# The last 32 tokens leave the expert-up product: their experts' rows are gathered and dotted during the value stage

**Profiler page.** One profiled execution on the slowest core, in us unless ns is written; L12 is line 12 of the kernel. 1 busy time (PEld: TensorE's weight loads), 2 busy tenths in 40 slices (PEclk: granted clock), 3 DMA queues, 4 the chain that ended last, 5 costly groups with the idle time before them and its releaser, 6 DMA issues.

```text
span 3571.2 us, 57777 instructions
## 1 busy us (share of the span) xinstructions
PE 3549.4 (99%) x19216; PEld 3156.1 (88%) x19216; DVE 2381.7 (67%) x4004; ACT 1978.1 (55%) x2933; POOL 1036.8 (29%) x557
## 2 busy tenths in 40 slices
PE   9999999999999999999999999999999999999998
PEld 8888999999998888888888889999999988888887
DVE  6766688885555665666687665888755556656666
ACT  5674555556665444444556755555666654444443
POOL 1000038888870000000011000488888700000000
PEclk9999999999999999999999999999999999999999
DMA  8765667778787777777667555677788777777774
GB/s 312 248 218 200 224 204 224 230 225 227 220 229 282 251 251 256 254 252 251 234 234 247 199 202 211 219 228 226 227 222 227 226 281 251 255 255 252 251 254 177
DMA packets 294648, 842.40 MB, mean 236 GB/s; under 512 B 98833, under 2 KB 198673, under 8 KB 210193
## 3 DMA queue, kind: packets, MB, share of 16 engines
q1 hardware_dynamic: 183952, 807.30, 65.0%
q0 software_dynamic: 73728, 0.29, 3.9%
q10 hardware_dynamic: 36864, 33.57, 2.8%
HBM read 771.57 MB, written 69.47 MB: 236 GB/s over the span
## 4 chain that ended last, share of the span: by engine, by line
PE 96%; DVE 2%; ACT 1%; issue 0%; POOL 0%; DMA 0%; DVEq 0%; SPq 0%; ACTq 0%
PE bank L490 27%; PE bank L492 14%; PE bank L742 12%; PE bank L744 12%; PE bank L743 12%; PE bank L505 5%; PE bank L507 5%; PE bank L506 5%; PE bank L533 1%; PE bank L546 1%; PE bank L562 1%; ACT scr L835 0%; PE bank L711 0%; PE bank L518 0%; ACT hi L806 0%
## 5 line engine op out<-in xcount | busy, mean ns | idle before, releaser
L1181 DVE TENSOR_TENSOR lo<-raw,hi 128x1024 fp32r<-128x1024 f32 x1284 | 1578.4, 1231 | 924.8 <-ACT hi L806 914.0
L806 ACT ACTIVATE hi<-raw 128x1024 fp32r<-128x1024 f32 x1284 | 1353.0, 1055 | 1232.0 <-PE bank L744 683.1
L1147 POOL DMA_INDIRECT gates_scratch<-sel,slots x512 | 974.6, 1903 | 720.7 <-issue 437.0
L490 PE MATMUL bank<-xhl,hi 128*128 128x512 f32 x4480 | 1084.5, 380 | 0.0
L490 PEld LDWEIGHTS bank<-xhl,hi 128*128 128x128 f32 x4480 | 796.4, 190 | 80.8
L742 PE MATMUL bank<-hi,xhl 128*128 128x512 f32 x2016 | 765.5, 380 | 1.0 <-DVE xhl L1699 1.0
L743 PE MATMUL bank<-lo,xhl 128*128 128x512 f32 x2016 | 765.2, 380 | 0.0
L744 PE MATMUL bank<-hi,xhl 128*128 128x512 f32 x2016 | 765.1, 380 | 0.0
L492 PEld LDWEIGHTS bank<-xhl,lo 128*128 128x128 f32 x4480 | 610.0, 191 | 37.0
L492 PE MATMUL bank<-xhl,lo 128*128 128x256 f32 x4480 | 613.9, 275 | 0.0
L742 PEld LDWEIGHTS bank<-hi,xhl 128*128 128x128 f32 x2016 | 382.0, 189 | 55.1 <-DVE lo L1181 2.1
(11 more groups left out here) (177 smaller groups left out, 2169.8 us busy)
## 6 DMA issues: line engine op xcount, KB each, us to landing
raw<-u_t SPq DMA_DIRECT2D x256, 1024.0 KB, 5.0
raw<-v_t SPq DMA_DIRECT2D x256, 1024.0 KB, 4.8
raw<-w_in SPq DMA_DIRECT2D x76, 1024.0 KB, 6.6
gates_scratch<-arena SPq DMA_DIRECT2D x32, 1024.0 KB, 8.5
raw<-w_out SPq DMA_DIRECT2D x32, 1024.0 KB, 4.9
raw<-wq SPq DMA_DIRECT2D x32, 1024.0 KB, 4.9
gelu_scratch<-gelu_out ACTq DMA_DIRECT2D x256, 128.0 KB
scr<-gelu_scratch SPq DMA_DIRECT2D x256, 128.0 KB, 4.6
```

The source lines that it names most:

```text
L490: pe.matmul(acc[:], w, xhl[:, c, :, :].rearrange("p a (b t) -> p a t b", b=NB), start=(c == 0), stop=False)
L806: act.activation(to[:], half, ACT.Copy).then_inc(hi_done, 1)
L1147: pool.indirect_dma_start(out=gate_dram[layer].rearrange("i p t -> (i p t)").unsqueeze(1), out_offset=bass.IndirectOffsetOnAxis(ap=slots[: ...
L1181: dve.tensor_tensor(wide_lo[v][:], half, wide_hi[v][:].bitcast(F32), ALU.subtract).then_inc(lo_done, 1)
```

**Old kernel.**

- median of 3 runs: 3573.68 us (3573.12 to 3574.45)
- profiled execution, span from the first to the last instruction: 3571.2 us
- profiled execution's own time beyond that span: not listed apart; the median of the runs is 2.5 us above the span
- TensorE busy: 3549.4 us (99%)
- VectorE busy: 2381.7 us (67%)
- ScalarE busy: 1978.1 us (55%)
- GpSimd busy: 1036.8 us (29%)
- DMA: 842.40 MB, mean 236 GB/s
- chain that ended last: TensorE 96%, of it the up stage's lines L490 27% and L492 14%, the value stage's L742 to L744 12% each

**Reference program.**

```python
def peer_ffn(x, wq, sub_keys, u, v):
    q = einsum('bld,dk->blk', x, wq)                # 8 heads x 2 halves x 128
    s = einsum('blhpc,hpnc->blhpn', q, sub_keys)    # scores of 128 + 128 keys per head
    s1, i1 = top_k(s[..., 0, :], 16); s2, i2 = top_k(s[..., 1, :], 16)
    top_s, pos = top_k(s1[..., :, None] + s2[..., None, :], 16)   # of 16 x 16 pairs
    eidx = take_along_axis(i1 * 128 + i2, pos)      # 128 experts of each token
    g = softmax(top_s, -1)
    # for each token t and each of its 128 experts k:
    h = einsum('td,tkd->tk', x, u[eidx])
    a = g * gelu(h)
    return einsum('tk,tkd->td', a, v[eidx])
```

**Change tried.** The dense up stage keeps 224 of the 256 tokens. The last 32 (tokens 96 to 127 of the second block) are computed from fetched rows, four experts of a token at a time, one on each quarter of the 128 partitions.

- `both_parts` takes a width: 448 and 224 columns instead of 512 and 256. Gelu tile, gate tile and their product are 224 wide; the 32 last columns of the stationary operands of the value stage are set to zero once.
- The routing is spread: the first of eight still takes 16 halves, the others 24 each.
- For each pair of heads SP writes slots and weights of the second block to DRAM and reads them back by quarters (`bounce` with 4 transfers, `repack` with 8). It also copies the 32 rows of x to the four quarters (`spread_rows`), behind the second load of the up stage.
- GpSimd scatters the first block as before (128 transfers) and the other 96 tokens of the second from the quarters (96 transfers). Then it fetches 32 times 128 rows of u and 32 times 128 rows of v, 1 MiB each, into a ring of three buffers; the fetch of one waits for the dot of the third before it.
- In the value stage VectorE makes 64 dots, at the halves 18k//5: 32 multiply-and-sum over 2048 columns, then ScalarE's gelu, then 32 scaled additions to `y_sum`.
- `y_sum` is split, and before the last body TensorE adds the four quarters to the PSUM banks of the second block with eight products by a fold matrix. The splits of halves 4 to 7 of the last body wait for that.
- The semaphores of the PEER block are shared by both layers, with counts that go on; loops of ScalarE and VectorE that held no dot or routing are written out where they now do.

```diff
+N_GATHERED = 32
+T_DENSE = L - N_GATHERED
+QUARTERS = P // N_GATHERED
+N_DOTS = NSEL // QUARTERS
+RING = 3
+def route_steps(n):
+    begin = 0 if n == 0 else 2 * BODY + (n - 1) * 3 * BODY
+    return [begin + (t if n == 0 else 3 * t // 2) for t in range(2 * BODY)]
+ROUTE_AT = {step: (n, t) for n in range(PH) for t, step in enumerate(route_steps(n))}
+DOT_IN_V_AT = {18 * k // 5: k for k in range(2 * N_DOTS)}
+HIDDEN_AT = {at for at, s in DOT_IN_V_AT.items() if s == N_DOTS - 1}.pop() + 1
+BOUNCE_AT = {(route_steps(2 * hp + 1)[15] + 3) // 2 + NRAW: hp for hp in range(PH // 2)}
...
+                    def spread_rows():
+                        sp.wait_ge(x_ready, layer + 1)
+                        for q in range(QUARTERS):
+                            sp.dma_start(x_rows[q * N_GATHERED:(q + 1) * N_GATHERED, :], x[P - N_GATHERED:P, NB - 1, :]).then_inc(x_rows_in, 16)
+                    def bounce(hp):
+                        sp.wait_ge(routed, pairs_before + NB * (hp + 1))
+                        for h in range(2):
+                            k = (2 * hp + h) * PK
+                            part = slice(h * PER_PAIR // 2, (h + 1) * PER_PAIR // 2)
+                            for src, dst in ((slots[:, NB - 1, k:k + PK], slots_dram[layer]), (sel[:, 2, NB - 1, k:k + PK], weights_dram[layer])):
+                                sp.dma_start(dst[hp, :, :, part].rearrange("q t k -> t q k"), by_quarter(src)).then_inc(bounced[hp], 16)
...
+                    for i in range(N_U // BODY):
+                        for j in range(NRAW):
+                            load(tiles(u_t), AT_U, i, j)
+                            if (i, j) == (0, 1):
+                                spread_rows()
+                            if i * NRAW + j in BOUNCE_AT:
+                                bounce(BOUNCE_AT[i * NRAW + j])
+                            if i * NRAW + j - 1 in BOUNCE_AT:
+                                repack(BOUNCE_AT[i * NRAW + j - 1])
...
-                    def both_parts(acc, wh, wl, chunks):
+                    def both_parts(acc, wh, wl, chunks, width=L):
                         for c, w in zip(chunks, wh):
-                            pe.matmul(acc[:], w, xhl[:, c, :, :].rearrange("p a (b t) -> p a t b", b=NB), start=(c == 0), stop=False)
+                            pe.matmul(acc[:, 0:2 * width], w, xhl[:, c, :, 0:width].rearrange("p a (b t) -> p a t b", b=NB),
+                                      start=(c == 0), stop=False)
                         for c, w in zip(chunks, wl):
-                            last = pe.matmul(acc[:, L:2 * L], w, xh[:, c, :].rearrange("p (b t) -> p t b", b=NB), start=False,
+                            last = pe.matmul(acc[:, width:2 * width], w, xh[:, c, 0:width].rearrange("p (b t) -> p t b", b=NB), start=False,
                                              stop=(c == DC - 1))
...
+                    pe.wait_ge(fold_rounded, 1)
+                    pe.wait_ge(y_hi_done, layer + 1)
+                    pe.wait_ge(y_lo_done, layer + 1)
+                    for q in range(D // W):
+                        pe.matmul(bank[4 + q][:], fold_r[:], y_hi[:, q * W:(q + 1) * W], start=False, stop=False)
+                        last = pe.matmul(bank[4 + q][:], fold_r[:], y_lo[:, q * W:(q + 1) * W], start=False, stop=False)
+                    last.then_inc(folded, 1)
...
                         elif ahead < BODY:
+                            act.wait_ge(folded, layer + 1)
                             split_hi(AT_V, i, ahead, first=True, to=wide_hi[ahead])
...
+                    def gelu_of_dots():
+                        act.wait_ge(dotted, layer * 2 * N_DOTS + N_DOTS)
+                        act.activation(dots[:], dots[:], ACT.Gelu).then_inc(dots_gelu, 1)
+                        act.activation(small[:, 48:49], lay_b[:, 2:3], ACT.Sqrt)
...
+                    def gather(s):
+                        u_side, g = s < N_DOTS, s % N_DOTS
+                        table = (u_rows if u_side else v_rows)[layer]
+                        pool.wait_ge(rows_found, layer * PH // 2 + g // PER_PAIR + 1)
+                        if s >= RING or layer:
+                            pool.wait_ge(dotted, layer * 2 * N_DOTS + max(s - RING + 1, 0))
+                        pool.indirect_dma_start(out=rows_in[s % RING], out_offset=None, in_=table,
+                                                in_offset=bass.IndirectOffsetOnAxis(ap=rows_q[:, g:g + 1], axis=0),
+                                                bounds_check=NE - 1).then_inc(gathered[s % RING], 16)
...
+                    def dot(s):
+                        dve.wait_ge(gathered[s % RING], 16 * (layer * len(range(s % RING, 2 * N_DOTS, RING)) + s // RING + 1))
+                        rows, g = rows_in[s % RING], s % N_DOTS
+                        if s < N_DOTS:
+                            dve.tensor_tensor_reduce(out=rows, in0=rows, in1=x_rows, scale=1.0, scalar=0.0, op0=ALU.mult, op1=ALU.add,
+                                                     accum_out=dots[:, g:g + 1]).then_inc(dotted, 1)
+                        elif g == 0:
+                            dve.tensor_scalar(y_sum, rows, dots[:, 0:1], None, ALU.mult).then_inc(dotted, 1)
+                        else:
+                            dve.wait_ge(dotted, layer * 2 * N_DOTS + s)
+                            dve.scalar_tensor_tensor(out=y_sum, in0=rows, scalar=dots[:, g:g + 1], in1=y_sum, op0=ALU.mult,
+                                                     op1=ALU.add).then_inc(dotted, 1)
...
                                 split_lo(AT_V, i, ahead, v=ahead)
+                            if at == HIDDEN_AT + 3:
+                                weigh_dots()
+                            if at in DOT_IN_V_AT:
+                                dot(DOT_IN_V_AT[at])
+                            if at == N_V - 2 * BODY + 5:
+                                dve.wait_ge(y_hi_done, layer + 1)
+                                dve.tensor_tensor(y_lo[:], y_sum, y_hi[:].bitcast(F32), ALU.subtract).then_inc(y_lo_done, 1)
```

More of the change, by code:

```diff
@@ L180, in build @@
         sel_t = sb("sel_t", [P, 3, L])
-        gelu_out = [sb(f"gelu_out{i}", [P, L]) for i in range(2)]
+        gelu_out = [sb(f"gelu_out{i}", [P, T_DENSE]) for i in range(2)]
         slots = sb("slots", [P, NB, NSEL], U32)
@@ new lines, in repack @@
+                    def repack(hp):
+                        sp.wait_ge(bounced[hp], 16 * 4 * (layer + 1))
+                        for src, dst in ((slots_dram[layer], slots_q), (weights_dram[layer], weights_q)):
+                            for q in range(QUARTERS):
+                                rows = dst[q * N_GATHERED:(q + 1) * N_GATHERED, hp, :, :]
+                                sp.dma_start(rows, src[hp, q].rearrange("(g t) k -> t g k", t=N_GATHERED)).then_inc(repacked[hp], 16)
+                    for i in range(N_U // BODY):
[7 more added lines that the diff above has]
+                                repack(BOUNCE_AT[i * NRAW + j - 1])
@@ new lines, in scatter_second @@
+                    def scatter_second(h):
+                        hp = h // 2
+                        if h % 2 == 0:
+                            pool.wait_ge(repacked[hp], 16 * 2 * QUARTERS * (layer + 1))
+                        if h or layer:
+                            pool.wait_ge(scattered[1], (layer * PH + h) * N_SCATTER_Q)
+                        for g in range(QUARTERS - 1):
+                            for k in range(h % 2 * PER_PAIR // 2, (h % 2 + 1) * PER_PAIR // 2):
+                                add_one(1, slots_q[:, hp, g, k:k + 1], weights_q[:, hp, g, k:k + 1])
@@ L1158, in _ @@
+                    scatter_second(4)
+                    scatter_first(6)
+                    scatter_second(5)
+                    scatter_first(7)
+                    scatter_second(6)
+                    scatter_second(7)
+                    for s in range(2 * N_DOTS):
+                        gather(s)
                     if layer + 1 < DEPTH:
@@ L1564, in _ @@
                     split_lo(AT_U, 0, NSPLIT - 1)
+                    own(scaled["all"])
+                    dve.sem_inc(x_ready, 1)
                     def step_ahead(i, j, last=False):
@@ L1705, in _ @@
                         own(mark(dve.tensor_scalar(token[:, 1:2], token[:, 0:1], float(P), None, ALU.add)))
-                    for n in range(NB * N_GROUP):
-                        route_pair(n)
-                    with dve.Fori(NB * PH, 4 * quarter - 1) as i:
-                        for j in range(BODY):
-                            step_ahead(i, j)
-                    for j in range(BODY):
-                        if j == BODY - 3:
+                    routing = None
+                    for at in range(4 * quarter * BODY):
+                        i, j = at // BODY, at % BODY
+                        last = i == 4 * quarter - 1
+                        if last and j == BODY - 3:
                             product(0, 0, first=True)
```

(20 more changed lines are left out.)

213 lines of the change are left out of this document (136 added, 77 removed).

**After the run.** Run time went down by 2.4%.

The changed kernel takes 3486.83 us (median of 4 runs, 3486.67 to 3488.73) against 3573.94 (3573.12 to 3574.45): a ratio of 0.9759, with a 95% interval from 0.9745 to 0.9772. The profiled execution's span is 3484.6 us, 86.6 less than before.

What follows compares the result with a forecast made beforehand. TensorE, busy 99% of the span, was taken as the bound. From 3571.2 us, -111 + 1.3 + 22 + 4 gave 3487.5; adding 2.5 for the median gave 3490 us, range 3455 to 3540.

Steps and rivals of the forecast that it cites:

- High products: Up stage: 448 columns instead of 512 save 27.3 ns a product, 111 us taken in all.
- Low products: Up stage: weight loads hold each product to 0.11 us, so 224 columns instead of 256 give nothing.
- Rival A: Up stage: low products follow their columns, 73 us less, 3417 us; chance 0.07.
- rival C: Up stage: products under 256 columns fall to the plain f32 rate, 310 us more, 3800 us; chance 0.10.
- deciding point of 0.131 us: Up stage: time of a low product from which the slower rival's case holds, 83 us over 4096 products.
- Fold and last body: Value stage: eight more matmuls per layer cost 3.5 us, 2.2 us of last-body waits go; net +1.3 us.
- Dots: Value stage, VectorE: 2.27 us each; those in odd halves delay TensorE 0.42 us, 52 of them, 22 us.
- price of lateness: Value stage: a low part of the gates 0.26 us late costs TensorE 0.48 us, so 0.22 more.
- Transfers: Value stage: gathers raise traffic from 255 to 347 GB/s; no time taken for it.
- Other engines: Up stage: short transfers and row copies ahead of loads cost 0 to 8 us, 3 taken.
- gelu of the dots: Half-way through the value stage: ScalarE's stop and table load cost about 0.5 us a layer, 1 us.
- The scatters: Up stage: 224 of them at 2.24 us end near 990 us, before the stage ends near 1062.

Runs made afterwards that it cites:

- the three runs: Changed kernel with 3840 of 4096 low products on 112 streamed columns, on 64 weight columns, or on both: 3486.23, 3438.63 and 3403.11 us.
- the odd run: Changed kernel with all 128 dots of both layers in odd halves of the value bodies: 3505.06 us, ratio 0.9808.
- the run with both cut: Changed kernel with 64 weight columns and 112 streamed columns in 3840 of 4096 low products: 3403.11 us.
- the last run: Changed kernel with dots in even halves from the 13th on, token-row copies later and first three gathers paced: 3468.81 us, ratio 0.9706.

**Why the prediction was right, and where its steps missed.**

3490 us were forecast, 3487 measured.

- **High products.** 27.3 ns each were forecast, 24.9 measured (1.73 to 1.53 us for eight): 102 us and not 111. Inside a group the starts lie 0.189 us apart, as interpolated from the earlier trace rows; the first step of a group takes 0.205, which the columns' slope couldn't show. The term was too large by 9 us, but most of that came back in the low products.
- **Low products.** "Nothing" was nearly right: 0.89 to 0.88 us for eight, by TensorE's starts some 6 us over all of them. It is all in the first step of a group, 0.096 us where the others take 0.112, as much shorter as the first step of a high group is longer. Taken together the two kinds gave 109 us where 111 were forecast. Their bound, read from two loads 0.11 us apart, is the one that the three runs show. Rival A, 3417 us, is out; so is rival C, whose deciding point of 0.131 us wasn't neared.
- **Fold and last body.** The eight products a layer are there, and behind the fold the value stage has no step of TensorE over 0.4 us, where the kernel before had three, the first of them in the earlier trace rows: as forecast. Without the change's fold, those waits are back in the run of the narrower products alone.
- **Dots.** 2.27 us each were forecast, 2.28 measured for the kind of the timeline above; a scaled add takes 2.35 where 2.36 less an overlap was forecast. A dot in an odd half was to cost 0.42 us and cost 0.37, for the low part came 0.20 us late as forecast but the price of lateness, taken from one row of the last body, was 0.05 too high. 52 places were counted and 50 cost: the first scaled add of a layer, which has nothing to add to, is shorter. 18.4 us and not 22. That the even halves are free was argued from the queue's order; the run with even dots shows it.
- **Transfers.** 347 GB/s for nothing were forecast; the stages move 340 and 334, and taking the fetches away gives nothing. The Trainium skill (DMA: Bandwidth & Descriptors, Where 436 GB/s comes from) has some 358 GB/s as the limit of the HBM side. The stages' mean lies below it, yet the run with even dots moved 420 GB/s for 6 us; a mean over a stage so near it left no mark here.
- **Other engines.** 3 us were put down for waits in the up stage. The sum is 2.4, but the cause was in good part another: the row copies that hold a u load were foreseen, the gelu stores that the first fetches hold up were not. No step of TensorE is late at the gelu of the dots, for which 1 us stood. The scatters end at about 1019 us and not 990, and still cost nothing.

By stages, the up stages gave 106.3 us where 108 were forecast (111 less 3), and the value stages took 19.6 where 24.3 were (1.3 + 22 + 1): the up stages gave less than forecast and the value stages took less, so the misses partly cancel, and that the sum came within 3 us of the span is in part luck. The mechanisms were the ones forecast but for the gelu stores, the first steps of the groups and the pairs of dots that the odd run showed.

**What to carry to other kernels.**

When a product is narrowed, ask first whether its columns or the load of its weights sets its time: only the first kind gives anything back. Work moved to an idle engine costs by its place in that engine's queue and not by its length: put it behind, not ahead of, the instruction that the bounding engine waits for soonest. Where a stage has idle transfer capacity on the mean, look at the first microseconds of the stage and at the small stores beside large fetches before calling the transfers hidden.

**What was not expected of the hardware.**

With 64 weight columns and 112 streamed columns TensorE's products start 0.058 us apart, so 0.11 us is no floor of its issue. The step of 2.37 us in the run with even dots was followed by products at half speed (granted share 0.53 over 3.5 us), the stand of 14 us in the run with both cut by 6 us at 0.52; after the step of 1.99 us at the turn of the stages in the last run the share stayed at 1.00. The length alone doesn't decide: in the run with both cut a wait of 2.03 us, at 665 us, was followed by 3.9 us at 0.56, and one of 2.20 us, at 753 us, by a share of 1.00. One fetch of 128 rows kept GpSimd busy for 1.35 to 1.38 us in the changed kernel (means of 64), where 2 were estimated.
